# In the second mixer of a two-block transformer kernel: ScalarE's weight splits paired and asked for ahead of the exponentials, the sinks added a step later, the memory's keys and values evacuated by VectorE

## The chip, the core and the metric

The kernel runs on one core of one Trainium2 chip. The metric is the device time of one execution in microseconds (us), the median of several; lower is better. Everything happens on five engines of that core: TensorE (PE in the profile, with its weight loads as PEld), VectorE (DVE), ScalarE (ACT), GpSimd (POOL), and SyncE (SP), which here only starts the transfers of weights.

## The reference

Two transformer stacks in sequence over 256 tokens of width 1024. The first stack has two layers: mixer_ab, then mixer_c, each followed by a feed-forward part and a gated embedding. The second stack has two layers with five kinds of attention, one of which attends to a fixed memory of 256 tokens. The change lies in mixer_c ("the second mixer") of the first stack, a windowed attention with 16 query heads in 4 groups, each group sharing a key/value head, and with one learned sink per head, which takes part in the softmax's denominator only:

```
sc = jnp.einsum('btkgd,bskd->bkgts', qj, kj) * scale
sc = jnp.where(valid, sc, -jnp.inf)
m = jnp.maximum(jnp.max(sc, -1), sink)
pr = jnp.exp(sc - m[..., None])
den = jnp.sum(pr, -1) + jnp.exp(sink - m)
pr = pr / den[..., None]
...
# in the second stack, layer l, from the memory alone:
mem_kv = _rms_norm(mem, mem_norm[l]) @ mem_w_kv[l]
k_e, v_e = [_heads(t, N_HEADS_GROUP) for t in jnp.split(mem_kv, 2, axis=-1)]
```

Since `mem_kv` depends on nothing but inputs, the kernel computes it for both layers early, as filling between the steps of mixer_c.

## The kernel before

Each engine has its own instruction list, written out by its own Python functions (`tensor_...`, `scalar_...`, `vector_...`, `gpsimd_...`), and runs it strictly in order; semaphores tie the lists together (`wait_ge` on one side, `then_inc` on the other).

**Weights.** All weight matrices come in panels of up to 1 MB through three raw slots. Each panel has two parts. To keep float32 accuracy every part is split in two halves: ScalarE rounds it (`scalar_split`, L679, `weights_high`), VectorE subtracts the rounded value from the raw one (`vector_split`, L785, `weights_low`), and TensorE makes three products for each pair of operands (L493, L494, L495). There are four slots for split parts (`n_half`). `scalar_split(k, upto)` and `vector_split(k, upto)` split all parts below `upto + 4` that are not yet split; a call whose `upto` brings nothing new issues nothing. A part can be split when TensorE has used the part four before it.

**Attention.** `skewed` runs the stages of the four groups against each other: in step x, in this order, the output transposes of group x-4, the weighted values of group x-3, the transposes of the probabilities of group x-2 (`turned`), the scores of group x-1, the output products of group x-4, and the preparation (`prepared`: transposing queries and keys) of group x. Every engine's attention function follows this same order. In `scores`, TensorE makes the scores (L1895), VectorE scales and masks them into S (L2040) and makes the row maxima (L2050, L2052) and the sinks' exponents (L2056), ScalarE takes the exponentials (L1966) and those of the sinks (L1971), and VectorE then adds the sinks into the denominators (L2058). The denominators are inverted two steps later in `values` (L2075).

**The filling.** The projection of the memory is eight parts long: four weight parts for layer 0 (`("mem", 0)`), four for layer 1. Each engine hands its share to the attention function as the generator `between`, and the attention function advances it once in each `prepared` and once in each `scores`, so that parts 0, 2, 4, 6 go with the preparation of groups 0 to 3 and parts 1, 3, 5, 7 with their scores. One part on TensorE is 12 products of 128x512 (four chunk-tile pairs by three). For one layer, two PSUM banks (of eight) are held from its first part to its last, one for each half of the memory's tokens. At the end they are evacuated with the scaling by `mem_inv` into `kvm`: before the change by ScalarE, L1806, in `scalar_memory_evacuated`, called for layer 0 in part 4 and for layer 1 in part 7.

**Banks.** `Banks.fill` gives out the eight PSUM banks in turn and makes TensorE wait until the bank's last content was read. After part 3 TensorE transposes group 2's queries and then its keys (L501, `k`) in `prepared`; the keys' transposes get the first bank of layer 0's memory, and part 4, first for layer 1, gets the second among its two. After part 7 come the output products of group 0: `tensor_deep_panel` needs four banks at once (`tensor_hold`), among them both of layer 1's memory.

Of the kernel before, what the change touches and what calls it, by code (L numbers as in the profile page):

```python
# [13 lines left out]
ALU = mybir.AluOpType  # L14
# [656 lines left out]
def scalar_split(k, upto):  # L671

    w = k.w
    for n in range(w.split_high, min(upto + w.n_half, len(w.parts))):
        j = w.parts[n][0]
        k.A.wait_ge(*k.raw_landed[j % w.n_raw].at(j))
        if n >= w.n_half:
            k.A.wait_ge(*k.s.products.at(("half", n - w.n_half)))
        k.A.copy(w.halves(n)[0], w.raw_part(n)).then_inc(*k.s.weight_high(n))  # L679
        w.split_high = n + 1  # L680
# [1109 lines left out]

def scalar_memory_projected(k):

    n, m = k.w.first(("mem_kv", 0, 0, 0)), k.mem
    for part in range(8):
        scalar_split(k, n + part)
        if part in (4, 7):
            scalar_memory_evacuated(k, (4, 7).index(part))
        yield


def scalar_memory_evacuated(k, l):
    m, key = k.mem, ("mem", l)
    k.A.wait_ge(*k.s.inverse.at("mem"))
    for t in range(NT):
        k.A.wait_ge(*k.s.products.at((key, 0, t)))
        k.A.activation(k.kvm[l][:, t, :], k.banks[key, 0, t][:, :], ACT.Copy, scale=m.inv[:, t:t + 1]).then_inc(*k.banks.read((key, 0, t)))  # L1806


def vector_memory_projected(k):
    n = k.w.first(("mem_kv", 0, 0, 0))  # L1810
    for part in range(8):
        vector_split(k, n + part)
        yield


# [137 lines left out]
def scalar_attention(k, a, work=None, finish=None, between=iter(())):  # L1953
    A, s, m, st = k.A, k.s, a.m, a.st

    def prepared(n):
        if not a.groups[n].shared:
            scalar_heads_turned(k, a, n)
        next(between, None)

    def scores(n):
        g, i = a.groups[n], n % 2
        for t, c0, nk in g.tiles():
            A.wait_ge(*s.row_max.at((st, n, t)))
            for hh in range(4):
                e = A.activation(m.S[:, i, hh, c0:c0 + nk], m.S[:, i, hh, c0:c0 + nk], ACT.Exp,  # L1966
                                 bias=m.mx[:, i, t, hh:hh + 1], accum_out=m.den[:, i, t, hh:hh + 1])
            e.then_inc(*s.exps((st, n, t)))
        if g.sink is not None:
            A.wait_ge(*s.sink_max.at((st, n)))  # L1970
            A.activation(m.den[:, i, 2:4, :], m.den[:, i, 2:4, :], ACT.Exp).then_inc(*s.sink_exps((st, n)))  # L1971
        next(between, None)

    def turned(n):
        g = a.groups[n]
        if n:
            A.wait_ge(*s.products.at((st, "values", n - 1)))
        for b in range(a.blocks(g)):
            if a.by_scalar(n, b):
                key = (st, "PT", n, b)  # L1980
                A.wait_ge(*s.products.at(key))
                A.copy(m.PT[:, b, :, :], per_head(k.banks[key][:, :], 4, P)).then_inc(*k.banks.read(key))

    def out_turned(n):
        g = a.groups[n]
        if g.out is not None:
            i, before = g.out[1] % a.slots, a.out_before(n)
            free = None if before is None else s.products.at(("half", k.w.first(a.key + (a.groups[before].out[2], 0)) + 1))
            scalar_feature_major(k, (st, "out T", n), 2, [v[:, 2 * i:2 * i + 2, :] for v in a.out], free=free)

    def out_products(n):
        if a.groups[n].out is not None:
            scalar_split(k, k.w.first(a.key + (a.groups[n].out[2], 0)))

    def next_ready(n):
        if work is not None:
            work(n + 1)

    def values(n):
        if finish is not None:  # L2000
            finish(n)
    skewed([(4, out_turned), (3, values), (2, turned), (1, scores), (4, out_products), (0, prepared), (0, next_ready)], len(a.groups))


# [12 lines left out]
def vector_attention(k, a, finish, work=None, between=iter(())):  # L2017
# [7 lines left out]
    def scores(n):  # L2025
# [27 lines left out]
        if g.sink is not None:  # L2053
            sk = m.den[:, i, 2:4, :]
            V.wait_ge(*s.row_max.last())
            V.tensor_tensor(sk, m.mx[:, i, :, :], spread(g.sink, 1, NT), ALU.add).then_inc(*s.sink_max((st, n)))  # L2056
            V.wait_ge(*s.sink_exps.at((st, n)))
            V.tensor_tensor(m.den[:, i, 0:2, :], m.den[:, i, 0:2, :], sk, ALU.add).then_inc(*s.exp_sums((st, n)))  # L2058
        next(between, None)

    def turned(n):
# [9 lines left out]
    def values(n):  # L2071
        i = n % 2
        rden, key = m.den[:, i, 0:2, :], (st, "values", n)
        V.wait_ge(*(s.exps.at((st, n, 1)) if a.groups[n].sink is None else s.exp_sums.at((st, n))))
        V.reciprocal(rden, rden).then_inc(*s.step())  # L2075
        V.wait_ge(*s.step.last())
        V.wait_ge(*s.products.at(key))
        finish(n, k.banks[key][:, :].rearrange("p (t h d) -> p t h d", t=NT, h=4), rden, key)
# [889 lines left out]
```

## Time and profile before

| | us |
|---|---|
| median of 3 runs | 1621.19 (1620.39 to 1621.22) |
| the profiled execution, its own time | 1618.95 |
| its span from first to last instruction | 1617.4 |

The profile is of one execution. "Busy" of an engine is the time in which it had an instruction running; a wait is read in the timeline, where an entry tells in brackets how long its engine had stood idle before it and which instruction of another engine ended that idle time. The granted clock is the share of TensorE's full clock that the chip let it have: 1.00 is 2.4 GHz, 0.50 is 1.2 GHz. The attention of mixer_c with the memory's projection takes the stretch from about 541 to 634 us.

### The profile page before, as it was taken

What the parts mean: (1) busy time and instruction counts of PE and PEld (TensorE: products, weight loads), DVE (VectorE), ACT (ScalarE), POOL (GpSimd) and SP (SyncE); (2) the same over time, 40 slices, a digit from 0 to 9 for tenths busy, and PEclk for the clock granted to TensorE, in tenths of its full rate; (3) what the DMA queues carried; (4) which work ended last, traced back from release to release, by engine and by line L of the source; (5) the groups of instructions that cost most, each with busy time, mean ns of one, the idle gap of its engine ahead of it and who ended that gap; (6) DMA issues with size and microseconds to landing.
All of it is one profiled execution on the core that took longest, in us unless ns stands there. A gap on an engine that the chain in (4) does not pass through costs nothing.

```text
span 1617.4 us, 26165 instructions
## 1 busy us (share of the span) xinstructions
PE 1491.2 (92%) x10922; PEld 1410.5 (87%) x10922; DVE 1008.6 (62%) x1518; ACT 776.7 (48%) x1206; POOL 125.1 (8%) x114
## 2 busy tenths in 40 slices
PE   5886987999999978999999988899999988999999
PEld 5875887999998768999999787799999777899999
DVE  4654446765458854665457665577766666587773
ACT  5423323544347453444337666544445666554443
POOL 0002231111000000111000000000100000001100
PEclk8978989999999989999999997999999998899999
DMA  7431202555546313565545411355556431245563
GB/s 244 131 105 52 79 26 80 182 183 182 183 156 208 130 53 105 163 194 182 192 160 171 163 61 55 98 180 181 184 179 192 139 115 53 79 151 187 163 202 107
DMA packets 186390, 228.45 MB, mean 141 GB/s; under 512 B 5921, under 2 KB 161057, under 8 KB 186273
## 3 DMA queue, kind: packets, MB, share of 16 engines
q1 hardware_dynamic: 185264, 222.01, 42.8%
q0 software_dynamic: 1008, 4.77, 0.8%
q8 instruction: 87, 1.43, 0.4%
q14 instruction: 31, 0.25, 0.0%
HBM read 225.72 MB, written 1.05 MB: 140 GB/s over the span
## 4 chain that ended last, share of the span: by engine, by line
PE 70%; DVE 16%; ACT 9%; issue 4%; POOL 1%; DMA 0%; ACTq 0%; DVEq 0%; SPq 0%; POOLq 0%
PE bank L493 20%; PE bank L494 19%; PE bank L495 19%; DVE weights_low L785 6%; ACT weights_high L679 4%; PE bank L501 2%; PE bank L992 2%; PE bank L1916 2%; ACT S L1966 2%; DVE cv L2759 1%; PE bank L1895 1%; DVE S L2040 1%; DVE cv L2756 1%; DVE pad L2746 1%; DVE cv L2765 0%
## 5 line engine op out<-in xcount | busy, mean ns | idle before, releaser
L785 DVE TENSOR_TENSOR weights_low<-weights_raw,weights_high 128x1024 fp32r<-128x1024 f32 (+3 forms) x421 | 507.0, 1225 | 364.9 <-ACT weights_high L679 364.7
L679 ACT CAST weights_high<-weights_raw 128x1024 fp32r<-128x1024 f32 (+3 forms) x421 | 424.4, 1030 | 312.4 <-PE bank L495 310.4
L493 PE MATMUL bank<-hT_high,weights_high 128*128 128x256 f32 (+1 forms) x1672 | 487.1, 291 | 36.3 <-DVE weights_low L785 11.1
L494 PE MATMUL bank<-hT_low,weights_high 128*128 128x256 f32 (+1 forms) x1672 | 482.4, 289 | 0.0
L495 PE MATMUL bank<-hT_high,weights_low 128*128 128x256 f32 (+1 forms) x1672 | 481.9, 288 | 0.0
L493 PEld LDWEIGHTS bank<-hT_high,weights_high 128*128 128x128 f32 (+1 forms) x1672 | 329.7, 197 | 43.7 <-issue 17.5
L494 PEld LDWEIGHTS bank<-hT_low,weights_high 128*128 128x128 f32 (+1 forms) x1672 | 329.5, 197 | 0.6
L495 PEld LDWEIGHTS bank<-hT_high,weights_low 128*128 128x128 f32 (+1 forms) x1672 | 329.0, 197 | 0.6
L493 PE MATMUL bank<-aT_high,weights_high 128*128 128x256 f32 x864 | 241.8, 280 | 0.2
L494 PE MATMUL bank<-aT_low,weights_high 128*128 128x256 f32 x864 | 240.9, 279 | 0.0
L495 PE MATMUL bank<-aT_high,weights_low 128*128 128x256 f32 x864 | 240.7, 279 | 0.0
L493 PEld LDWEIGHTS bank<-aT_high,weights_high 128*128 128x128 f32 x864 | 162.2, 188 | 0.6 <-DVE weights_low L785 0.6
L495 PEld LDWEIGHTS bank<-aT_high,weights_low 128*128 128x128 f32 x864 | 162.2, 188 | 0.0
L494 PEld LDWEIGHTS bank<-aT_low,weights_high 128*128 128x128 f32 x864 | 161.8, 187 | 0.0
L493 PE MATMUL bank<-weights_high,hT_high 128*128 128x512 f32 (+1 forms) x288 | 115.6, 401 | 2.0 <-issue 1.4
L494 PE MATMUL bank<-weights_low,hT_high 128*128 128x512 f32 (+1 forms) x288 | 112.5, 391 | 0.0
L495 PE MATMUL bank<-weights_high,hT_low 128*128 128x512 f32 (+1 forms) x288 | 112.3, 390 | 0.0
L1966 ACT ACTIVATE S<-S,mx 128x256 f32<-128x256 f32 (+1 forms) x128 | 57.3, 448 | 61.6 <-DVE mx L2048 39.6
L493 PEld LDWEIGHTS bank<-weights_high,hT_high 128*128 128x128 f32 x288 | 55.9, 194 | 13.4 <-issue 3.0
L495 PEld LDWEIGHTS bank<-weights_high,hT_low 128*128 128x128 f32 x288 | 55.6, 193 | 10.6
L494 PEld LDWEIGHTS bank<-weights_low,hT_high 128*128 128x128 f32 x288 | 55.7, 193 | 9.6
L2711 ACT ACTIVATE cv<-cv 128x512 f32<-128x512 f32 x22 | 13.9, 633 | 95.9 <-DVE cv L2759 95.9
(414 smaller groups left out, 1862.6 us busy)
## 6 DMA issues: line engine op xcount, KB each, us to landing
weights_raw<-in_w_up SPq DMA_DIRECT2D x32, 1024.0 KB, 5.4
weights_raw<-in_w_down SPq DMA_DIRECT2D x32, 1024.0 KB, 4.9
weights_raw<-in_ffn_w_gate SPq DMA_DIRECT2D x22, 1024.0 KB, 5.3
weights_raw<-in_ffn_w_up SPq DMA_DIRECT2D x22, 1024.0 KB, 5.4
weights_raw<-in_w_in SPq DMA_DIRECT2D x20, 1024.0 KB, 5.0
weights_raw<-in_w_in_ab SPq DMA_DIRECT2D x16, 1024.0 KB, 6.0
weights_raw<-in_ffn_w_down SPq DMA_DIRECT2D x16, 1024.0 KB, 5.2
weights_raw<-in_w_o SPq DMA_DIRECT2D x10, 1024.0 KB, 5.0
```

The costliest lines, as they stand in the source:

```text
L493: k.E.matmul(out, xh, wh, start=first, stop=False)
L494: k.E.matmul(out, xh, wl, start=False, stop=False)
L495: return k.E.matmul(out, xl, wh, start=False, stop=last)
L501: mm = k.E.transpose(bank[0:src.shape[-1], i * P:(i + 1) * P], src, k.ident)
L679: k.A.copy(w.halves(n)[0], w.raw_part(n)).then_inc(*k.s.weight_high(n))
L785: k.V.tensor_tensor(low, w.raw_part(n), high.bitcast(F32), ALU.subtract).then_inc(*k.s.weight_low(n))
L992: mm = k.E.matmul(bank[:, hd * P:(hd + 1) * P], x(hd), y(hd), start=True, stop=True)
L1895: mm = E.matmul(bank[:, x * nk:(x + 1) * nk], m.QK[i][p0:p0 + d, c, t * P:(t + 1) * P], m.QK[i][p0:p0 + d, g.key_block(c), 0:nk], start=Tr ...
L1916: mm = E.matmul(bank[:, (t * 4 + hh) * 64:(t * 4 + hh + 1) * 64], m.PT[:, b, hh, :], g.values(hh, u), start=(x == 0), stop=(x == len(block ...
L1966: e = A.activation(m.S[:, i, hh, c0:c0 + nk], m.S[:, i, hh, c0:c0 + nk], ACT.Exp, bias=m.mx[:, i, t, hh:hh + 1], accum_out=m.den[:, i, t, ...
L2040: op = V.scalar_tensor_tensor(dst, bank, g.scale, spread(g.mask[:, c0:c0 + nk], 1, per), ALU.mult, ALU.add)
L2746: V.tensor_tensor(m.pad[:, q, :, 2:], k.banks[key][:, :].rearrange("p (k n) -> p k n", k=2), R, ALU.mult).then_inc(*k.banks.read(key))
```

## The change

It has three parts. (1) The generators `between` for the splits ask for `n + part - part % 2`, so that odd parts bring nothing new and even ones bring two weight parts; and ScalarE, in groups with a sink, advances its generator ahead of the exponentials and no longer behind them. (2) VectorE no longer waits in `scores` for the sinks' exponentials to add them; the addition stands in `values`, two steps later. (3) The evacuation into `kvm` moves from ScalarE to VectorE, from parts 4 and 7 to parts 3 and 7.

```diff
 def scalar_memory_projected(k):
+    n = k.w.first(("mem_kv", 0, 0, 0))
+    for part in range(8):
+        scalar_split(k, n + part - part % 2)
+        yield
+
+
+def vector_memory_projected(k):
     n, m = k.w.first(("mem_kv", 0, 0, 0)), k.mem
     for part in range(8):
-        scalar_split(k, n + part)
-        if part in (4, 7):
-            scalar_memory_evacuated(k, (4, 7).index(part))
-        yield
-
-
-def scalar_memory_evacuated(k, l):
-    m, key = k.mem, ("mem", l)
-    k.A.wait_ge(*k.s.inverse.at("mem"))
-    for t in range(NT):
-        k.A.wait_ge(*k.s.products.at((key, 0, t)))
-        k.A.activation(k.kvm[l][:, t, :], k.banks[key, 0, t][:, :], ACT.Copy, scale=m.inv[:, t:t + 1]).then_inc(*k.banks.read((key, 0, t)))
-
-
-def vector_memory_projected(k):
-    n = k.w.first(("mem_kv", 0, 0, 0))
-    for part in range(8):
-        vector_split(k, n + part)
+        vector_split(k, n + part - part % 2)
+        if part % 4 == 3:
+            l = part // 4
+            k.V.wait_ge(*k.s.inverse.at("mem"))
+            for t in range(NT):
+                key = (("mem", l), 0, t)
+                k.V.wait_ge(*k.s.products.at(key))
+                k.V.tensor_scalar(k.kvm[l][:, t, :], k.banks[key][:, :], m.inv[:, t:t + 1], None, ALU.mult).then_inc(*k.banks.read(key))
         yield
...
 # scalar_attention
     def scores(n):
         g, i = a.groups[n], n % 2
+        if g.sink is not None:
+            next(between, None)
...
             A.activation(m.den[:, i, 2:4, :], m.den[:, i, 2:4, :], ACT.Exp).then_inc(*s.sink_exps((st, n)))
-        next(between, None)
+        else:
+            next(between, None)
...
 # vector_attention, scores
             V.tensor_tensor(sk, m.mx[:, i, :, :], spread(g.sink, 1, NT), ALU.add).then_inc(*s.sink_max((st, n)))
-            V.wait_ge(*s.sink_exps.at((st, n)))
-            V.tensor_tensor(m.den[:, i, 0:2, :], m.den[:, i, 0:2, :], sk, ALU.add).then_inc(*s.exp_sums((st, n)))
         next(between, None)
...
 # vector_attention, values
-        V.wait_ge(*(s.exps.at((st, n, 1)) if a.groups[n].sink is None else s.exp_sums.at((st, n))))
+        if a.groups[n].sink is None:
+            V.wait_ge(*s.exps.at((st, n, 1)))
+        else:
+            V.wait_ge(*s.sink_exps.at((st, n)))
+            V.tensor_tensor(rden, rden, m.den[:, i, 2:4, :], ALU.add).then_inc(*s.exp_sums((st, n)))
+            V.wait_ge(*s.exp_sums.at((st, n)))
         V.reciprocal(rden, rden).then_inc(*s.step())
```

Lines below the first hunk move by up to four: L1806 becomes L1810 on VectorE, L1948 becomes L1946, L1982 L1983, L2013 L2014, L2040 L2041, L2056 L2057, L2058 L2077, L2075 L2079, L2099 L2103, and TensorE's L1895 and L1916 become L1893 and L1914.

VectorE's list from the sinks' exponents of group 1 (its scores, step 2) to the reciprocal of group 0's denominators (step 3), before:

```order
L2056 TENSOR_TENSOR den<-mx,rows 128x8
L2058 TENSOR_TENSOR den<-den 128x8
L785 TENSOR_TENSOR weights_low<-weights_raw,weights_high 128x1024
L2013 COPY QK<-bank 128x256
L785 TENSOR_TENSOR weights_low<-weights_raw,weights_high 128x1024
L2075 RECIPROCAL den<-den 128x8
```

and now:

```order
L2057 TENSOR_TENSOR den<-mx,rows 128x8
L1810 TENSOR_SCALAR kvm<-bank,mem_inv 128x512 x2
L2014 COPY QK<-bank 128x256
L785 TENSOR_TENSOR weights_low<-weights_raw,weights_high 128x1024 x2
L2077 TENSOR_TENSOR den<-den 128x8
L2079 RECIPROCAL den<-den 128x8
```

The addition of the sinks has gone from behind the exponents to ahead of the reciprocal, the evacuation of layer 0's memory stands in its old place, and the copy of group 2's keys is ahead of both subtractions.

ScalarE's list from the sinks' exponentials of group 1 to the first exponentials of group 2, before:

```order
L1971 ACTIVATE den<-den 128x8
L679 CAST weights_high<-weights_raw 128x1024
L1948 COPY QK<-bank 128x512
L679 CAST weights_high<-weights_raw 128x1024
L1806 ACTIVATE kvm<-bank,mem_inv 128x512 x2
L1982 COPY PT<-bank 128x512
L1966 ACTIVATE S,den<-S,mx 128x128 x4
```

and now:

```order
L1971 ACTIVATE den<-den 128x8
L1946 COPY QK<-bank 128x512
L679 CAST weights_high<-weights_raw 128x1024 x2
L1983 COPY PT<-bank 128x512
L1966 ACTIVATE S,den<-S,mx 128x128 x4
```

The evacuation is gone, and the copy of the queries has moved ahead of the first of the two splits. No split stands directly ahead of the exponentials: there the generator is asked for an odd part.

ScalarE's list from the sinks' exponentials of group 3, the last, to the first output of group 1, before:

```order
L1971 ACTIVATE den<-den 128x8
L679 CAST weights_high<-weights_raw 128x1024
L1806 ACTIVATE kvm<-bank,mem_inv 128x512 x2
L679 CAST weights_high<-weights_raw 128x1024
L690 CAST hT_high<-bank 128x512
```

and now:

```order
L1971 ACTIVATE den<-den 128x8
L679 CAST weights_high<-weights_raw 128x1024 x2
L690 CAST hT_high<-bank 128x512
```

Here too the evacuation, that of layer 1's memory, has left ScalarE; on VectorE it stands directly behind the sinks' exponents (now L2057) of group 3. TensorE's, GpSimd's and SyncE's lists are the same but for line numbers.

## Rows read from the trace of the kernel before

**Rows 1.** The page, part 1: busy us (share of the span) and instructions.

```profile
PE 1491.2 (92%) x10922; PEld 1410.5 (87%) x10922; DVE 1008.6 (62%) x1518; ACT 776.7 (48%) x1206; POOL 125.1 (8%) x114
```

**Rows 2.** Waits of 541 to 634 us: total us, times, longest.

```profile
PE bank L501 <- ACT kvm L1806: 5.2, 1, 5.2
PE bank L493 <- DVE weights_low L785: 5.0, 1, 5.0
```

**Rows 3.** TensorE's timeline: start, us, line, operation, idle before.

```profile
571.80 0.69 PE L501 MATMUL bank<-consts,k 128*128 128x128 f32 x2 [5.21 <-ACT kvm L1806]
572.37 0.80 PE L493 MATMUL bank<-weights_high,memT_high 128*128 128x512 f32 x1
...
576.75 2.79 PE L1916 MATMUL bank<-proj,PT 128*128 128x64 f32 x24
...
586.53 0.48 PE L493 MATMUL bank<-weights_high,memT_high 128*128 128x512 f32 x1
...
589.42 0.60 PE L501 MATMUL bank<-consts,mixed 128*128 128x128 f32 x4
...
604.23 0.55 PE L493 MATMUL bank<-hT_high,weights_high 128*128 128x256 f32 x1 [4.99 <-DVE weights_low L785]
...
612.48 0.60 PE L501 MATMUL bank<-consts,mixed 128*128 128x128 f32 x4
...
616.78 0.36 PE L493 MATMUL bank<-hT_high,weights_high 128*128 128x256 f32 x1
...
622.61 0.60 PE L501 MATMUL bank<-consts,mixed 128*128 128x128 f32 x4
```

**Rows 4.** ScalarE's timeline.

```profile
559.05 0.57 ACT L1948 COPY QK<-bank 128x512 f32<-128x512 f32 x1
559.53 1.04 ACT L679 CAST weights_high<-weights_raw 128x1024 fp32r<-128x1024 f32 x1
...
571.07 1.25 ACT L1806 ACTIVATE kvm<-bank,mem_inv 128x512 f32<-128x512 f32 x2
...
602.77 1.25 ACT L1806 ACTIVATE kvm<-bank,mem_inv 128x512 f32<-128x512 f32 x2
```

**Rows 5.** VectorE's timeline.

```profile
560.32 0.42 DVE L2013 COPY QK<-bank 128x256 f32<-128x256 f32 x1
560.66 1.22 DVE L785 TENSOR_TENSOR weights_low<-weights_raw,weights_high 128x1024 fp32r<-128x1024 f32 x1
...
566.42 0.17 DVE L2056 TENSOR_TENSOR den<-mx,rows 128x8 f32<-128x8 f32 x1
568.84 0.17 DVE L2058 TENSOR_TENSOR den<-den 128x8 f32<-128x8 f32 x1 [2.25 <-ACT den L1971]
...
595.50 1.89 DVE L2040 SCALAR_TENSOR_TENSOR S<-bank,consts 128x512 f32<-128x512 f32 x3 [0.92 <-PE bank L1895]
...
599.55 0.17 DVE L2056 TENSOR_TENSOR den<-mx,rows 128x8 f32<-128x8 f32 x1
```

**Rows 6.** Groups of instructions: count | busy us, mean ns | idle before.

```profile
L2181 DVE SCALAR_TENSOR_TENSOR proj<-bank,inv,rows 128x512 f32<-128x512 f32 x6 | 4.2, 741 | 0.0
L851 DVE TENSOR_SCALAR mixed<-bank,cols 128x256 f32<-128x256 f32 x4 | 2.2, 543 | 1.5 <-ACT pair_sum L746 0.8 <-ACT pair_squares L746 0.6
L1806 ACT ACTIVATE kvm<-bank,mem_inv 128x512 f32<-128x512 f32 x4 | 2.5, 676 | 0.0
```

**Rows 7.** Stretches: length, busy by engine (PE first), granted clock, DMA.

```profile
604.20:609.70 5.50, 5.47 (x26) 5.50 (x27) 1.23 (x1) 0.76 (x1) 0.00 (x0) 0.50 0.37 108
545.50:547.70 2.20, 0.00 (x0) 0.02 (x1) 2.17 (x6) 0.00 (x0) 0.00 (x0) 1.00 1.02 385
548.40:555.10 6.70, 6.65 (x21) 5.06 (x22) 6.56 (x14) 0.61 (x3) 0.00 (x0) 0.50 0.30 122
632.10:633.50 1.40, 0.03 (x1) 0.04 (x1) 0.69 (x1) 1.40 (x2) 0.00 (x0) 1.00 1.07 375
633.50:640.00 6.50, 5.98 (x48) 5.78 (x48) 5.26 (x8) 5.35 (x12) 2.21 (x2) 1.00 0.48 135
```

## Prediction, made before the changed kernel ran

> **What bounds the kernel now.** I read the page's busy times first: TensorE is busy for 92% of the span, VectorE for 62%, ScalarE for 48% [rows 1]. So the kernel is TensorE's, and this change, which takes nothing from TensorE's list, can only give back time in which TensorE stands still, or time that it loses at a low clock afterwards. The second view is the list of waits over the attention of the second mixer: TensorE stands for 5.2 us on ScalarE's evacuation `kvm`, once, and for 5.0 us ahead of an L493, which the view puts down to VectorE's L785 [rows 2]. Both are single stops, so the third view is TensorE's timeline around them [rows 3], beside those of ScalarE and VectorE [rows 4, 5].
>
> Stop A ends at 571.80, when the transposes of group 2's keys get the first bank of layer 0's memory; it began 5.21 us earlier, at 566.59 [rows 3]. The content of that bank was complete by then, since it is TensorE's own part 3. ScalarE came to it at 571.07 [rows 4], behind group 1's exponentials, a copy and two splits.
>
> Stop B ends at 604.23 and began 4.99 us earlier, at 599.24 [rows 3]. The view names L785. But the weights of group 0's output panel are its own parts n+8 and n+9, which VectorE subtracted in the step before; the L785 named is that of n+10, which nobody needs yet. What the code makes TensorE wait for here is the four held banks, two of them layer 1's memory, and ScalarE's second pair of evacuations runs from 602.77 for 1.25 us, to 604.02 [rows 4]. I take B too for a stop on `kvm`, with 0.21 us from the evacuation to the product.
>
> Behind either stop TensorE runs at 1.2 GHz for a while: the granted clock is 0.50 over 604.20 to 609.70 [rows 7]. Part 4 took from 572.37 to 576.75, 4.38 us, where part 6 takes from 586.53 to 589.42, 2.89 us, for the same work; and the output products of group 0 took from 604.23 to 612.48, 8.25 us, where those of group 1 take from 616.78 to 622.61, 5.83 us [rows 3].
>
> **The change part by part.**
>
> *The paired splits.* On ScalarE the call ahead of the exponentials asks for an odd part and issues nothing. What changes is that its copy of queries, 0.48 us from start to start (559.05 to 559.53) [rows 4], comes ahead of the first cast. VectorE's copy of keys, 0.34 us (560.32 to 560.66) [rows 5], goes ahead of the first subtraction too and is done while it waits for that cast. The subtractions end 0.48 - 0.34 = 0.14 us later. Ahead of the next scores that is 0.14 us on VectorE, in groups 1 to 3. In group 1 it is on the path to A; in group 3 VectorE stood 0.92 us waiting for TensorE's scores [rows 5], which covers it. If that cover were gone it would cost 0.14 us more. The split parts themselves are used several us later.
>
> *The sinks.* VectorE's wait for them is 2.25 us in group 1 (568.84) [rows 5] and occurs four times. Nothing else of TensorE's waited for it directly. It matters because the evacuation now stands at this place: with the old wait ahead, VectorE would come to `kvm` at about 569.0, now at 566.42 + 0.1 = 566.5. The addition itself (0.17 us) and its own wait stand ahead of the reciprocal in `values`, and the sinks' exponentials are then long done. In group 3's step this adds some 0.2 us to VectorE, again inside the 0.92 us. No engine gets a transfer more or less; SyncE's queue starts weight transfers when VectorE's subtractions free a slot, at most 0.14 us later, and earlier where the whole stretch is earlier.
>
> *The evacuation.* ScalarE's took 676 ns each [rows 6]. The trace has no VectorE instruction of exactly this kind (a bank of 512 columns, one factor per token). Nearest is L2181, which reads a bank of the same size with such a factor and an added operand: 741 ns [rows 6]. From below: 1.89 us for three L2040, 0.63 us each [rows 5]. From above: L851, with two factors over 256 columns, 543 ns, doubled, 1.09 us [rows 6]. I take 0.74 us for one and 1.4 us for two, as neighbours overlap a little. So VectorE pays no more than a tenth of a microsecond above what ScalarE paid. The Trainium skill says in "VectorE: DVE Perf Modes", section "Specifications", that ScalarE sits closer to PSUM, and its table under "The TRN2 errata" gives fixed terms by which a 512-column read of PSUM would be some 0.57 us on ScalarE and 0.66 on VectorE, an estimate from that page: a rule against the change. By these figures the evacuations would cost 0.09 us more each on their new engine, and the sum below would be about 0.3 us better; the trace has ScalarE's with a scale at 0.68, so most of the page's difference is not there.
>
> **Stop A after.** VectorE starts `kvm` at 566.5 + 0.14 = 566.7; part 3 was complete ahead of 566.59, so it hardly waits. The first bank is free at 567.4, the second at 568.1. Part 4, which needs the second, starts at about 568.1 and at full clock takes 2.89 us, to 571.0. It ended at 576.75. **A gives 5.75 us**, of which 1.49 is clock. The stop shrinks to under a microsecond ahead of the transposes.
> Behind `kvm` on VectorE stand the copy of group 2's keys, two subtractions and the reciprocal: none of them comes later than before, since their own waits end earlier with TensorE's transposes. From here everything is TensorE-bound as it was, 5.75 us earlier.
>
> **Stop B after.** TensorE ends part 7 at 599.24 - 5.75 = 593.49. VectorE issues group 3's sinks' exponents at 599.55 - 5.75 = 593.80, starts `kvm` at 593.9, and has both banks free at 595.3. With the 0.21 us, output products start at 595.5 instead of 604.23: 8.73 us in all, so B gives 3.0 on its own. TensorE then still stands for 2.0 us. If its clock stays up, the products take 5.83 us, not 8.25: 2.42 more. **Sum: 5.75 + 2.98 + 2.42 = 11.15 us.** ScalarE has group 3's exponentials and its next cast behind it at 602.77 - 5.75 = 597.0 and the one after it a microsecond later [rows 4]; TensorE needs these parts behind the output products, from 595.5 + 5.8 = 601.3 on. From 604 to 632 TensorE had no stop, so nothing else gets in the way, and beyond that the order is unchanged.
>
> The profiled execution took 1618.95 us, and so would take 1607.8. The timed runs' median is 2.2 us above it; the difference goes on the median: 1621.19 - 11.15 = **1610.0 us**.
>
> **The rivals.**
>
> *The clock falls after the shorter stop B.* The rows show it going both ways: TensorE stood for 2.2 us from 545.50 and the clock was 0.50 from 548.40 to 555.10; it stood for 1.4 us from 632.10 and stayed at 1.00 through 640 [rows 7]. Two microseconds lies between. If it falls, the products lose between half of the 2.42 and, over a stretch like the 6.7 us one, 3.3 us: the gain is 10 to 7.8, the time about 1612.2. Against a gain beyond the forecast speaks only that VectorE's price may be 0.63: four of them, 0.4 us, 1609.6.
>
> *B is L785's after all.* Then the evacuation doesn't matter there; n+10 is split behind group 3's exponentials as before, B stays as it is, 5.75 us earlier, with its low clock. 1615.4 us. For it: the view's name [rows 2]. Against it: the waits in the code.
>
> *The waits are coupled the other way: VectorE becomes the bound.* Each of its two evacuations ends later by what VectorE is late. Its cover in group 3 is 0.92 us, of which I spend 0.34. Should scores, copies and subtractions be some 2 us later in each step, as when the bank reads slow each other down, about 4 us would be lost: 1614.
>
> *Slower than before.* One mechanism could do that: VectorE reads these banks much more slowly than L2181 does, while TensorE waits for both of each pair. Each extra microsecond per evacuation costs four, less the clock. The gain is gone when one takes 0.74 + 11.15/4 = 3.5 us, and 4.3 us would make the kernel 3.2 us slower (0.2%). Against it: L2181 takes 0.74 [rows 6]. It would give 1624.
>
> *Nothing changes*, if TensorE's part 3 were not what fills the bank, or the chain had a second cause ending at the same time. A's wait is 5.21 us with nothing else in its place; I see none. 1621.
>
> **How the numbers follow.** Chances: the sum with the clock up 0.48; the clock down after B 0.28; L785 0.08; VectorE late 0.10; nothing 0.04; slower 0.02. The predicted time is that of the first, 1610.0. The range for 8 in 10 reaches from 1607.5 (the first case with the lower price and the low-clock stretches elsewhere falling well) to 1615, which takes in the clock's case whole, VectorE's, and leaves out part of L785's. What a measurement of this kernel can tell from no change is about 0.2%, 3.2 us. Faster by more than that: 0.94; within it: 0.04; slower: 0.02.
>
> **What would show it.** Step A: TensorE's stop ahead of the keys' transposes under 1 us, two L1810 of about 0.74 us starting near 566.7, the granted clock at 1.00 through part 4. Step B: a stop of about 2 us behind part 7, ended by VectorE's `kvm`. The clock: L493 with 256 columns every 0.12 us behind it, or every 0.21. The sinks: no idle time of VectorE on L1971. I am wrong if TensorE's second stop is still 5 us, if L1810 takes over a microsecond, or if a new stop appears between 571 and 593, where VectorE's margin is the smallest.

## The result and the profile after

| | before | changed |
|---|---|---|
| median, us | 1620.79 of 4 (1620.27 to 1621.22) | 1605.6 of 4 (1600.45 to 1607.78) |
| profiled execution, its own time | 1618.95 | 1605.61 |
| its span | 1617.4 | 1604.3 |

The ratio is 0.9902, 95% interval [0.9878, 0.9926]: by the medians the changed kernel is 15.2 us faster, where 11.15 was forecast, and its 1605.6 us lies below the range of 1607.5 to 1615. In a second comparison it ran at 1605.17 us beside a before of 1618.84 (24 runs): 0.9918 [0.9903, 0.9932], 13.7 us by the medians and 13.3 by the ratio.

TensorE's timeline of the changed kernel, the rows that answer to [rows 3], with the first row of the attention ahead of them and the first one behind it (the L493 with `hT`, which stood at 633.47 before):

```profile
539.84 0.66 PE L501 MATMUL bank<-consts,proj 128*128 128x128 f32 x4 [0.31 <-DVE proj L943]
...
566.21 0.44 PE L501 MATMUL bank<-consts,k 128*128 128x128 f32 x2 [2.05 <-DVE kvm L1810]
566.87 0.51 PE L493 MATMUL bank<-weights_high,memT_high 128*128 128x512 f32 x1 [0.22 <-DVE kvm L1810]
...
571.23 2.89 PE L1914 MATMUL bank<-proj,PT 128*128 128x64 f32 x24
...
595.83 0.36 PE L493 MATMUL bank<-hT_high,weights_high 128*128 128x256 f32 x1 [2.01 <-DVE kvm L1810]
...
622.65 0.38 PE L493 MATMUL bank<-hT_high,weights_high 128*128 128x256 f32 x1 [1.40 <-DVE hT_low L795]
```

Both stops are now put down to `kvm` on VectorE. They last 2.05 (and 0.22 more ahead of the second bank) and 2.01 us, where they lasted 5.21 and 4.99. The attention takes 622.65 - 539.84 = 82.81 us. VectorE's timeline, which answers to [rows 5], shows where the evacuations stand:

```profile
565.33 0.17 DVE L2057 TENSOR_TENSOR den<-mx,rows 128x8 f32<-128x8 f32 x1
565.41 1.41 DVE L1810 TENSOR_SCALAR kvm<-bank,mem_inv 128x512 f32<-128x512 f32 x2
566.76 0.42 DVE L2014 COPY QK<-bank 128x256 f32<-128x256 f32 x1
...
569.15 2.36 DVE L785 TENSOR_TENSOR weights_low<-weights_raw,weights_high 128x1024 fp32r<-128x1024 f32 x2 [1.97 <-ACT weights_high L679]
...
594.13 0.17 DVE L2057 TENSOR_TENSOR den<-mx,rows 128x8 f32<-128x8 f32 x1
594.22 1.41 DVE L1810 TENSOR_SCALAR kvm<-bank,mem_inv 128x512 f32<-128x512 f32 x2
```

The wait of 2.25 us behind L2057 has gone, and the pair of evacuations follows the exponents at once. The times of one evacuation (least, median, most, in ns), by its line:

```profile
L1810 DVE TENSOR_SCALAR kvm<-bank,mem_inv x4: 741/746/750, 565.4 to 594.9; 128x512 f32<-128x512 f32 x4
```

And the stretches that answer to [rows 7], first two of the kernel before (the second is its whole attention), then one of its second profile at the same place as the first, then four of the changed kernel:

```profile
838.50:845.20 6.70, 6.70 (x33) 6.70 (x33) 3.92 (x9) 0.89 (x2) 0.00 (x0) 0.50 0.48 157
541.10:633.40 92.30, 77.83 (x488) 67.64 (x488) 52.52 (x91) 38.74 (x101) 2.05 (x4) 0.89 0.27 90
```

```profile
839.70:846.40 6.70, 6.70 (x32) 6.70 (x33) 3.90 (x9) 0.89 (x2) 0.00 (x0) 0.50 0.48 157
```

```profile
547.60:550.90 3.30, 3.30 (x14) 2.28 (x12) 3.20 (x9) 0.00 (x0) 0.00 (x0) 0.50 0.50 196
568.10:571.40 3.30, 3.30 (x10) 2.52 (x9) 2.25 (x2) 1.97 (x3) 0.00 (x0) 0.50 0.00 0
595.80:601.80 6.00, 5.97 (x50) 6.00 (x51) 2.36 (x2) 2.60 (x7) 0.00 (x0) 1.00 0.12 27
827.00:834.00 7.00, 6.62 (x54) 6.47 (x55) 5.87 (x11) 1.83 (x4) 0.00 (x0) 1.00 0.44 150
```

The clock is the 0.50 or 1.00 behind the figures of the five engines. Here it stayed up behind stop B, and it fell behind stop A, though that one is now short. And it stayed up at 827, the same place in the program as 838 of before, where it had been down for 6.7 us in both profiles of the kernel before.

**Where the 13.1 us between the two spans went.** Four rows of TensorE that both traces have cut the span: the first L501 of the attention, the first L493 behind it, the first L653 of `pair_squares` (838.19 before, 827.38 now) and an L493 of a later stage (1043.32 before). Each column is the difference of two starts, in us, and the last column what is left of the span. The second pair of lines is a further execution of each kernel (the first two experiments). The four rows of the kernel before, and L653 of the changed one:

```profile
541.08 0.66 PE L501 MATMUL bank<-consts,proj 128*128 128x128 f32 x4 [0.31 <-DVE proj L943]
...
633.47 0.39 PE L493 MATMUL bank<-hT_high,weights_high 128*128 128x256 f32 x1 [1.40 <-DVE hT_low L795]
...
838.19 1.65 PE L653 MATMUL bank<-consts,pair_squares 128*128 128x1 f32 x8 [0.90 <-ACT pair_squares L743]
...
1043.32 0.39 PE L493 MATMUL bank<-hT_high,weights_high 128*128 128x256 f32 x1 [1.46 <-DVE hT_low L795]
```

```profile
827.38 0.83 PE L653 MATMUL bank<-consts,pair_squares 128*128 128x1 f32 x6 [0.90 <-ACT pair_squares L743]
```

| kernel | start of the attention | attention | to L653 | to L493 at 1043 | rest |
|---|---|---|---|---|---|
| before | 541.08 | 92.39 | 204.72 | 205.13 | 574.1 |
| changed | 539.84 | 82.81 | 204.73 | 202.05 | 574.9 |
| before, again | 542.28 | 92.38 | 204.75 | 205.15 | 575.8 |
| changed, again | 541.76 | 82.77 | 204.64 | 201.85 | 576.1 |

The attention gives 9.6 us in both pairs. Some 3.1 to 3.3 us come from a stretch 200 us further on in which no instruction differs; in the first pair 2.6 of the 3.1 come from its first 8 us, where the clock was down before and is up now. What is left lies in code that both kernels share: in the first pair 1.24 us gained ahead of the attention and 0.8 lost behind the last row, in the second 0.5 and 0.3.

### The profile page after: what moved, and what is told of

The parts are those of the page before. It is cut to its first block, busy times and chain, and to the rows that moved or that the text cites. A ratio compares the mean times of both kernels' runs of the same rounds, so it can differ in the third digit from the quotient of the medians.

```text
span 1604.3 us, 26165 instructions
## 1 busy us (share of the span) xinstructions
PE 1480.7 (92%) x10922; PEld 1400.0 (87%) x10922; DVE 1011.2 (63%) x1522; ACT 774.7 (48%) x1202; POOL 125.3 (8%) x114
## 3 DMA queue, kind: packets, MB, share of 16 engines
HBM read 225.72 MB, written 1.05 MB: 141 GB/s over the span
## 4 chain that ended last, share of the span: by engine, by line
PE 70%; DVE 16%; ACT 8%; issue 4%; POOL 1%; DMA 0%; ACTq 0%; DVEq 0%; SPq 0%; POOLq 0%
PE bank L493 20%; PE bank L495 20%; PE bank L494 20%; DVE weights_low L785 6%; ACT weights_high L679 4%; PE bank L501 3%; PE bank L1914 2%; PE bank L992 2%; DVE cv L2763 1%; ACT S L1966 1%; PE bank L1893 1%; DVE cv L2760 1%; DVE S L2041 1%; DVE pad L2750 1%; DVE cv L2769 0%
## 5 line engine op out<-in xcount | busy, mean ns | idle before, releaser
L785 DVE TENSOR_TENSOR weights_low<-weights_raw,weights_high 128x1024 fp32r<-128x1024 f32 (+3 forms) x421 | 506.8, 1225 | 371.6 <-ACT weights_high L679 371.3
L493 PE MATMUL bank<-hT_high,weights_high 128*128 128x256 f32 (+1 forms) x1672 | 485.8, 291 | 34.3 <-DVE mixed L2103 10.8
L493 PEld LDWEIGHTS bank<-hT_high,weights_high 128*128 128x128 f32 (+1 forms) x1672 | 328.5, 196 | 41.3 <-DVE hT_low L795 18.4
L493 PE MATMUL bank<-aT_high,weights_high 128*128 128x256 f32 x864 | 242.1, 280 | 0.2
L493 PEld LDWEIGHTS bank<-aT_high,weights_high 128*128 128x128 f32 x864 | 162.2, 188 | 0.6 <-DVE weights_low L785 0.6
L493 PE MATMUL bank<-weights_high,hT_high 128*128 128x512 f32 (+1 forms) x288 | 116.7, 405 | 2.0 <-issue 1.4
L493 PEld LDWEIGHTS bank<-weights_high,hT_high 128*128 128x128 f32 x288 | 56.6, 197 | 13.4 <-issue 3.0
```

Of the source, the lines that this page charges most:

```text
L493: k.E.matmul(out, xh, wh, start=first, stop=False)
L785: k.V.tensor_tensor(low, w.raw_part(n), high.bitcast(F32), ALU.subtract).then_inc(*k.s.weight_low(n))
```

## The experiments

A ratio is always to the kernel before, timed beside it.

**Both kernels again**, without an edit, to see what one profile is worth.

> The changed kernel once more, unedited. Its three timed runs and its profile spread over 7.3 us, those of before over 1.0. Theory L (the 4 us beyond the sum of the prediction are luck of where the low clock falls in each execution): the median moves by a microsecond or more from 1605.6, towards 1608 to 1610, and the stretches at a low clock lie elsewhere than in the first profile. Theory S (the change itself saves clock further down, around 830 us of the program): the median stays within 1 us of 1605.6, and again no low clock behind the sums of the feed-forward part at about 828 us.

> The kernel before once more, unedited, for a second profile of it. Theory L: its median stays at 1620 to 1622, but its low-clock stretches differ from those of the first profile by several, for instance none at 838 to 845 us. Theory S: the low clock at 838 to 845 is there again.

Measured: the changed kernel 1605.17 us, 0.9918 [0.9903, 0.9932]; the kernel before 1619.16 us, 0.9998 [0.9987, 1.0009]. The low clock at 838 was there again in the kernel before, and absent again in the changed one. Both are what theory S said (the saving there belongs to the changed kernel); the last two experiments test what it hangs on. The 24 runs of before beside these reach from 1615.29 to 1621.39 with a median of 1618.84. The three runs from which the prediction started, with 1621.19, lay near the upper edge of what this kernel does. But its median isn't a fixed number either: 17 runs beside the second set of experiments have 1618.78, and 17 beside the third have 1620.64. In the changed kernel's second profile stop A was still shorter, and the clock fell at B in its stead. TensorE's timeline and its stretches on both sides of B:

```profile
568.15 0.44 PE L501 MATMUL bank<-consts,k 128*128 128x128 f32 x2 [0.87 <-DVE kvm L1810]
...
596.23 0.35 PE L493 MATMUL bank<-hT_high,weights_high 128*128 128x256 f32 x1 [2.01 <-DVE kvm L1810]
```

```profile
566.90:597.10 30.20, 26.98 (x174) 22.43 (x173) 21.31 (x41) 17.36 (x58) 0.00 (x0) 1.00 0.21 71
597.20:600.20 3.00, 3.00 (x16) 3.00 (x16) 2.32 (x2) 1.61 (x2) 0.00 (x0) 0.50 0.00 0
```

Here the output products start 596.23 - 541.76 = 54.47 us after the start of the attention, and the forecast had 595.5 - 541.08 = 54.4. From there to the end of the attention it took 28.30 us (it ended at 624.53), the first profile 622.65 - 595.83 = 26.82: the low clock cost 1.5 us. The first profile had paid the same amount at A instead (part 4 took 571.23 - 566.87 = 4.36 us and not 2.89).

**The pairing of the splits undone**: the whole first part of the change, ScalarE's call ahead of the exponentials too. The evacuation stays on VectorE, behind the split of its part.

```diff
-        scalar_split(k, n + part - part % 2)
+        scalar_split(k, n + part)
...
-        vector_split(k, n + part - part % 2)
+        vector_split(k, n + part)
...
 # scalar_attention, scores
-        if g.sink is not None:
-            next(between, None)
...
-        else:
-            next(between, None)
+        next(between, None)
```

> The change with only its paired splits taken back: sinks added late, evacuation on VectorE, one part split in every step, ScalarE's behind the exponentials. The prediction's theory (pairing is worth 0.14 us and nothing else): 1605 to 1606, like the changed kernel. Rival: in parts 3 and 7 VectorE's subtraction stands ahead of the evacuation and waits for a cast behind the exponentials (cast at 568.7, subtraction done at 570.9 in the trace of before, so the evacuation starts no earlier than the 571.07 of before; in part 7 at 604.1 against 602.77): both stops of TensorE stay at 4.5 to 6 us, and the time is 1620 to 1623.

Measured: 1616.48 us, 0.9986 [0.9976, 0.9996]; attention 93.44 us. VectorE's timeline in group 1, and TensorE's two stops:

```profile
564.08 0.17 DVE L2054 TENSOR_TENSOR den<-mx,rows 128x8 f32<-128x8 f32 x1
...
567.43 1.23 DVE L785 TENSOR_TENSOR weights_low<-weights_raw,weights_high 128x1024 fp32r<-128x1024 f32 x1 [3.18 <-ACT weights_high L679]
568.57 1.40 DVE L1810 TENSOR_SCALAR kvm<-bank,mem_inv 128x512 f32<-128x512 f32 x2
```

```profile
569.37 0.69 PE L501 MATMUL bank<-consts,k 128*128 128x128 f32 x2 [5.13 <-DVE kvm L1810]
...
603.47 0.55 PE L493 MATMUL bank<-hT_high,weights_high 128*128 128x256 f32 x1 [6.45 <-DVE kvm L1810]
```

With a split for every part, a subtraction stands between the exponents and `kvm`. Its cast is made by ScalarE behind the exponentials, so VectorE waits 3.18 us for it and the evacuation with it. Of the 9.6 us nothing is left, and 1.05 are lost. The rival had this right for the stops, but not its 1620 to 1623 us: as a whole the kernel is 2.3 us faster than before by its ratio, and its profile has 201.74 us for the stretch up to 1043 where before has 205.13, which is the clock's part, below.

**The evacuation ahead of the split**, unpaired. The edit is that of the run before, and in `vector_memory_projected` parts 3 and 7 evacuate first:

```diff
-        vector_split(k, n + part - part % 2)
-        if part % 4 == 3:
+        if part % 4 != 3:
+            vector_split(k, n + part)
+        else:
...
+            vector_split(k, n + part)
```

> As the run with the splits unpaired, but in parts 3 and 7 VectorE evacuates ahead of its subtraction. If the only worth of pairing is that it takes this subtraction (and its wait for a cast behind the exponentials) out of the evacuation's way, the stretch takes 83 to 84 us like the changed kernel, and the time is 1604 to 1608. If pairing has another worth, it is slower than that.

Measured: 1605.54 us, 0.9918 [0.9904, 0.9932]; attention 82.61 us. VectorE's timeline:

```profile
566.93 1.41 DVE L1811 TENSOR_SCALAR kvm<-bank,mem_inv 128x512 f32<-128x512 f32 x2
...
570.21 1.23 DVE L785 TENSOR_TENSOR weights_low<-weights_raw,weights_high 128x1024 fp32r<-128x1024 f32 x1 [1.86 <-ACT weights_high L679]
```

The evacuation starts 566.93 - 541.51 = 25.42 us into the attention (the changed kernel: 565.41 - 539.84 = 25.57). The attention is as short as the changed kernel's. What the pairing is worth there is that it takes the subtraction out of the evacuation's way; the order of two calls does the same.

**The sinks undone**: added in `scores` again, the rest as changed.

```diff
 # vector_attention, scores
+            V.wait_ge(*s.sink_exps.at((st, n)))
+            V.tensor_tensor(m.den[:, i, 0:2, :], m.den[:, i, 0:2, :], sk, ALU.add).then_inc(*s.exp_sums((st, n)))
...
 # vector_attention, values
-            V.wait_ge(*s.sink_exps.at((st, n)))
-            V.tensor_tensor(rden, rden, m.den[:, i, 2:4, :], ALU.add).then_inc(*s.exp_sums((st, n)))
...
```

> The change with only the sinks taken back: VectorE waits 2.25 us for their exponentials in each step and adds them there, then evacuates. My theory: the evacuations start 2.4 us later than in the changed kernel, both stops grow by about that, the clock falls behind both, and of 11 to 15 us gain 2 to 6 are left: 1615 to 1619. Rival (the wait is covered, since TensorE has long been stopped by something else): 1605 to 1607.

**The sinks alone**: the kernel before with the addition moved to `values`, and nothing else.

> The kernel before with only the sinks added late. VectorE loses four idle times of 2.25 us, but nobody who matters waits for it: the attention stays at 93 us and the time within 2 us of 1618.8. Rival (VectorE's time counts by itself): 1 to 4 us quicker in the attention.

Measured: undone 1613.37 us, 0.996 [0.9946, 0.9974], attention 90.15 us; alone 1619.96 us, 0.9993 [0.9982, 1.0004], attention 91.77 us. With the sinks undone VectorE and TensorE show:

```profile
567.00 0.17 DVE L2059 TENSOR_TENSOR den<-den 128x8 f32<-128x8 f32 x1 [2.24 <-ACT den L1971]
567.09 1.41 DVE L1810 TENSOR_SCALAR kvm<-bank,mem_inv 128x512 f32<-128x512 f32 x2
```

```profile
567.89 0.44 PE L501 MATMUL bank<-consts,k 128*128 128x128 f32 x2 [4.45 <-DVE kvm L1810]
...
599.80 0.55 PE L493 MATMUL bank<-hT_high,weights_high 128*128 128x256 f32 x1 [4.46 <-DVE kvm L1810]
```

The wait of 2.24 us delays the evacuation by as much (567.09 - 539.10 = 27.99 us into the attention, 2.42 later), twice, and both stops grow by 2.4. That makes 4.8 of the 7.3 us by which the attention is longer; the other 2.5 are about what the low clock took behind the old B [rows 3], and it is low here too: the product at 599.80 takes 0.55 us, 0.36 at 595.83 of the changed kernel. By itself the wait costs nothing that can be measured in the kernel's time. The median of 1613.37 lies below the 1615 to 1619 expected: of the gain 6.5 us are left by the ratio, where at most 6 were expected.

**The evacuation undone**: on ScalarE, in parts 4 and 7, in a kernel otherwise as changed. ScalarE now advances its generator ahead of the exponentials, so part 7's evacuation stands ahead of those of group 3.

```diff
 def scalar_memory_projected(k):
...
+        if part in (4, 7):
+            scalar_memory_evacuated(k, (4, 7).index(part))
...
 def vector_memory_projected(k):
...
-        if part % 4 == 3:
...
-                k.V.tensor_scalar(k.kvm[l][:, t, :], k.banks[key][:, :], m.inv[:, t:t + 1], None, ALU.mult).then_inc(*k.banks.read(key))
```

> The change with only the evacuation taken back to ScalarE: layer 0 in part 4, layer 1 in part 7, which now stands ahead of group 3's exponentials. Stop A stays as in the kernel before (31.3 us for 541 to 572). At stop B ScalarE takes the memory's products as soon as they are there, at about 599.3 in the times of before, and frees both banks by 600.7: the stop falls from 5.0 to about 1.5 us and the clock may stay up; the exponentials come 2.5 us later than before and are needed only 13 us after that. The attention takes 87 to 89.5 us, the time 1611 to 1616. If VectorE had to do it for B to shrink: 93 us and 1618.

Measured: 1610.97 us, 0.9946 [0.9934, 0.9958]; attention 86.19 us. TensorE's and ScalarE's timelines:

```profile
572.52 0.69 PE L501 MATMUL bank<-consts,k 128*128 128x128 f32 x2 [6.53 <-ACT kvm L1806]
...
601.03 0.36 PE L493 MATMUL bank<-hT_high,weights_high 128*128 128x256 f32 x1 [0.93 <-issue]
```

```profile
598.79 0.69 ACT L1806 ACTIVATE kvm<-bank,mem_inv 128x512 f32<-128x512 f32 x1 [3.35 <-PE bank L495]
600.14 0.69 ACT L1806 ACTIVATE kvm<-bank,mem_inv 128x512 f32<-128x512 f32 x1 [0.66 <-PE bank L495]
```

At A all is as before: the transposes start 572.52 - 541.64 = 30.88 us into the attention, and in the kernel before 571.80 - 541.08 = 30.72 (the stop is longer, 6.53 us, since TensorE came to it earlier). At B ScalarE stands ready before each bank is complete, and the stop falls to 0.93 us, less than VectorE's 2.01. So the engine was never the matter, only what stood ahead of the evacuation in its list. The attention (87 to 89.5 us expected) and the time (1611 to 1616) both came out just below what was expected.

**Other banks instead**: the kernel before, and the changed one, each with two jumps of the rotation, so that neither the keys' transposes and part 4 nor the four held banks of the output products get a bank of the memory that is still to be read.

```diff
 # tensor_attention: ahead of the output products
+            if st == "c":
+                k.banks.turn = 0
...
 # tensor_attention, prepared: ahead of the transposes of the keys
+        if kv == 2:
+            k.banks.turn = 5
```

> The kernel before, all three parts of the change left out, but TensorE takes other banks at the two places where it stopped: the keys' transposes of group 2 and the first products of the memory's layer 1 take banks 5, 6, 7, and group 0's output products take banks 0 to 3, none of them holding unread memory products. Theory (both stops are bank waits for kvm): both stops vanish although ScalarE evacuates as late as before, and the attention of the second mixer takes 5.2 + 1.9 + 5.0 + 2.4 = 14 us less than the 93.0 of before; the time falls to 1601 to 1606. Rival (the second stop is a wait for the split weights): it stays at 3 to 5 us, and the stretch gains 7.

> The changed kernel with the same choice of banks. Its own stops of 2.1 us each, and the low clock behind one of them, should go: the stretch of 83.4 us falls by 4 to 5 to about 79, as in the one before with other banks. 1600 to 1603. If VectorE's evacuation had a worth of its own beyond freeing banks early, this one would be quicker than the last by more than a microsecond.

Measured: the kernel before with these banks 1602.03 us, 0.9903 [0.989, 0.9916]; the changed one 1600.08 us, 0.9887 [0.9873, 0.9902]. TensorE's and ScalarE's timelines and the attention as one stretch, all of the first:

```profile
566.65 0.38 PE L501 MATMUL bank<-consts,k 128*128 128x128 f32 x2
...
592.00 0.28 PE L493 MATMUL bank<-hT_high,weights_high 128*128 128x256 f32 x1
```

```profile
571.30 1.26 ACT L1806 ACTIVATE kvm<-bank,mem_inv 128x512 f32<-128x512 f32 x2
...
595.71 1.25 ACT L1806 ACTIVATE kvm<-bank,mem_inv 128x512 f32<-128x512 f32 x2
```

```profile
541.30:618.70 77.40, 73.10 (x488) 64.08 (x488) 52.36 (x91) 38.84 (x101) 2.06 (x4) 0.96 0.34 108
```

and that of the second:

```profile
540.90:618.30 77.40, 73.06 (x488) 64.06 (x488) 55.23 (x95) 36.57 (x97) 2.06 (x4) 0.96 0.33 109
```

The transposes and the output products no longer wait for anything (no bracket), although ScalarE evacuates as late as ever, 4.7 and 3.7 us behind them. The attention takes 77.4 us in both, 15 less than before, and the granted clock over it is 0.96 instead of 0.89. This shows the cause of both stops: banks that are asked for again before they are read. With that gone the change has nothing left to give in this stretch, and the two medians, 2 us apart with intervals that overlap, don't tell these versions apart. Either beats the changed kernel in the attention by 5.4 us; as a whole kernel the second, the fastest of this study, has an interval that ends at 0.9902 where that of the changed kernel, in the comparison of 24 runs, begins at 0.9903.

**Useless products ahead of 838**: one linear of the second layer's feed-forward, between the attention and that stretch, gets extra 128x256 products whose result is overwritten; 5 in the kernel before, 23 in the changed one.

```diff
+        for _ in range(extra if i == 0 else 0):
+            k.E.matmul(bank[:, 0:SEQ], w[0][:, 0, :], xT[0][:, 0, :], start=True, stop=True)
```

> The kernel before with five more products of 128x256 on TensorE, useless ones, at about 700 us of the program, far from the change: 0.6 us more work. Theory S' (the 2 to 4 us that all kernels with a shortened mixer gained between 838 and 1043 us come from arriving there at another moment against the chip's clock control, and any delay of the right length does it): the low clock at 838 to 845 goes, the stretch 838 to 1043 falls from 205 to about 202 us, and the time is 1 to 3 us below before. Rival (it belongs to the change): 0.6 us slower than before, stretch unchanged.

> The changed kernel with 23 more useless products of 128x256 at about 690 us, 2.8 us more work. If the changed kernel's gain between 838 and 1043 us (205.1 us before, 202 after) is only a matter of the moment at which it arrives, these 2.8 us put it about where the kernel before arrives against the clock control: the low clock behind the sums at 838 comes back, the stretch takes 205 us again, and the time is 1605.4 + 2.8 + 3 = 1611. Rival (the gain there belongs to the change): the stretch stays at 202 and the time is 1608.

Measured: 5 in the kernel before 1616.89 us, 0.9991 [0.9983, 1.0]; 23 in the changed one 1612.95 us, 0.995 [0.9937, 0.9963]. One stretch of each from the start of L653's stage on, first of the kernel before with 5:

```profile
839.00:846.00 7.00, 6.38 (x52) 6.22 (x53) 5.77 (x11) 2.07 (x5) 0.00 (x0) 1.00 0.48 151
```

and of the changed one with 23:

```profile
832.50:838.00 5.50, 5.50 (x27) 5.50 (x28) 2.92 (x8) 0.35 (x2) 0.00 (x0) 0.50 0.60 191
```

The 5 products cost 205.33 - 204.72 = 0.6 us, and in the profile the clock is up where it had been down: 201.75 us for the stretch to 1043 instead of 205.13. The 23 cost 207.41 - 204.73 = 2.7 us and bring the low clock back into the changed kernel: 205.19 instead of 202.05. Here no instruction of the attention was touched, and the 3.1 to 3.4 us went and came. These are one profile each. Of the timed runs, those with 5 products bear it out: the work alone would give 1.0004, above their interval. Those with 23 agree but don't decide: their ratio is 0.0032 above the changed kernel's 0.9918, or 5.2 us, and the two intervals leave room for the 2.7 us of work alone.

## Why the prediction was right, and where it was not

The forecast of 1610.0 us came out 4.4 too high. Half of that is the 2.2 us that the anchor, below, put on top. The other half shows in the profiled execution, 1605.61 us where 1607.8 was forecast for it: 3.1 us of clock around 838 that the sum left out, less 1.5 of clock at A and B that it counted and that did not come, and some 0.5 in code that both kernels share. Where the stops are, what ends them and when the evacuation starts, the prediction had right.

**Both stops are `kvm`: shown.** The switched banks remove both without moving the evacuation. The rival that L785 ends B is wrong: the view's name was that of the last of several semaphores by the profile, and the code's waits were the better guide.

**The evacuation's place and price: right.** VectorE started `kvm` 25.57 us into the attention (forecast 566.7 - 541.08 = 25.62), the pair took 1.4 us, one 0.746 (forecast 0.74), and stop B kept 2.01 (forecast 2.0). The chosen neighbour, L2181 [rows 6], was the right one. VectorE is 0.07 us slower at this read than ScalarE was. The Trainium skill, "VectorE: DVE Perf Modes", section "The TRN2 errata", has it slower too; by an estimate from its fixed terms the gap would be 0.09 us, and the two reads 0.66 and 0.57 us, where the runs show 0.746 and 0.676. So most of the page's difference is there, and the prediction was wrong to say that it is not: its own 0.74 against 0.68 was already two thirds of it. The rivals of a late VectorE and of a slow read fall with this.

**The sinks: right**, and dearer than their 2.25 us, since the delay counts twice and the clock comes on top: 7.3 us of attention without this part, nothing with this part alone.

**The paired splits: the step that failed in its reasoning.** The prediction put them down as 0.14 us later in groups 1 to 3 and asked only when the split parts are used. It didn't ask what the subtraction would do to the evacuation behind it on VectorE. Without the pairing (or another order) the whole gain in the attention is gone. The sum was not harmed, since it took the order as changed: here the number came out right without the reason.

**The clock: a term mis-sized.** Of the forecast 11.15 us the attention gave 9.6. The 3.9 us of clock counted at A and B (1.49 and 2.42) came in short by 1.5: once because TensorE came to A 1.2 us early (564.16 - 539.84 = 24.32 us into the attention, before 566.59 - 541.08 = 25.51), stood there longer and had the low clock in part 4, and once behind B, which is the first rival, priced at 1.2 to 3.3 us and measured at 1.5. TensorE was early because the low clock behind its first stop in the attention lasted 3.3 us (0.50 over 547.60 to 550.90), where before and in the changed kernel's second profile it lasted 6.7. With the sinks undone and with the evacuation undone it was as short and TensorE as early (24.3 us); without the paired splits TensorE came at 25.5 us in spite of the short low clock, since a stop of 1.13 us ahead of group 1's scores took its place. The sum's case, these short stops with the clock up both in part 4 and behind B, occurred in no profile. In the four with stops as short as these (changed, changed again, evacuation first, 23 products) the low clock fell once each, in the first behind A and in the other three behind B, and the attention took 82.6 to 82.8 us in all four.

**"Beyond that the order is unchanged": the step that failed in the number.** The sum took it as "beyond that the time is unchanged", and put the clock there at nothing; the lower end of the range had about 2 us for it (1609.6 with VectorE's lower price, and 1607.5). The stretch from 838 to 1043 was 3.1 to 3.3 us shorter in both pairs, because a low clock of 6.7 us that the kernel before shows in both profiles is absent in both of the changed kernel. The useless products show that this needs nothing from the change: a shift of 0.6 us took it away there, one of 2.7 us gave it back here. Nor does the change assure it: the evacuation-first kernel has the low clock and 205.13 us there in its profile, an execution of 1608.96 us, the slowest of its six, whose median is 1605.54. Over the thirteen profiles five have 205.1 to 205.2 us there, five 201.7 to 202.1, and three, with a shorter low clock, 203.6 to 204.2. What decides at one arrival or another I can't read from these traces; the starts within the span don't order them, since the kernel before with 5 products comes at 839.6 and doesn't have it, and the kernel before again comes at 839.4 and has it. That stays open.

**The anchor.** The forecast put the profiled execution's 1618.95 us 2.2 us too low and the median of three, 1621.19, in its place. By 24 runs the median is 1618.84, by another 17 it is 1620.64, so the anchor was 0.5 to 2.4 us too high. Against the first of these, 1618.84 - 11.15 would have been 1607.7, where 1605.17 was measured beside it. The second comparison then adds up from the two profiles taken again: 9.6 us in the attention and 3.3 behind it, 12.9 of the 13.3 measured. In the first comparison there are another two microseconds by the medians; its profiles have 1.24 us ahead of the attention, in identical code, and lose 0.8 of it again at the end. Where the rest comes from no profile shows.

## What to carry to other kernels

When an engine waits for a bank, ask first whether it has to be that bank: two jumps of a rotation gave 15 us in this stretch, and moving the work that frees the bank, with changes to two engines' lists, 9.6. When an instruction moves, price it by what stands ahead of it in its new list and what that waits for, since one subtraction with a late operand cost here all that the move gave. And take a change's gain from its own stretch: the whole kernel's time holds some microseconds of clock that any shift may move.

## What the runs showed of the hardware

TensorE's clock is the least steady part of this kernel. The same stop of 2.01 us at B was followed by a clock of 1.00 in one profile of the changed kernel and of 0.50 in the other. A low clock behind the shortened stops lasted about 3.3 us (0.50 over 568.10 to 571.40), at 838 of the kernel before 6.7 us, and further down in the same profile 17 us (0.50 over 971.50 to 988.50). With identical code ahead of it, the attention starts between 538.2 and 542.3 us in the thirteen profiles of this study, all edits of which come later in the program; why is open. The kernel before ran between 1611.96 and 1622.29 us in its timed runs. So a kernel with more work or a longer attention can be as fast or faster: five more products gave 0.9991 [0.9983, 1.0], and the attention that took 1.05 us longer (splits undone) 0.9986 [0.9976, 0.9996].
